# Two gate blocks kept on the chip, keys turned ahead of state products, and norms in two halves of the tokens

### Which function is being tuned?

```python
def layer(x, pos, state, w):
    h = rmsnorm(x, n1)
    z, xbc, dt, q, k, vr, g, gate, xr = split(h @ w_in)
    y_ssd = ssd_group(...)        # conv, 16 heads, scan in chunks, gated norm
    y_ret = retention_group(...)  # rotary, 4 heads, scan in chunks, norm
    y_lru = rglru_group(...)      # conv, gated linear recurrence
    x = x + concat(y_ssd, y_ret, y_lru) @ w_out
    return x + peer_ffn(rmsnorm(x, n2))

def chunked_scan(q, k, v, log_a, s0):   # S_t = exp(log_a_t) S_{t-1} + k_t^T v_t,  y_t = q_t S_t
    ...

def peer_ffn(x, wq, keys, u_tab, v_tab):
    # 8 heads choose 16 of 128 x 128 experts by two sets of 128 keys
    act = gelu(einsum('td,ted->te', x, u_tab[idx]))
    return einsum('te,ted->td', gate * act, v_tab[idx])
```

### What does the change do?

Three things change. **Gates:** only the first four of six blocks of gates go to HBM (`NSTORED`); the fifth and sixth stay in the two `stage` buffers, which no longer share their place with `gt` and `W`. `gt` is smaller, its second buffer lies in `blk`. `gating` multiplies in two instructions, one with the loaded gates and one with those in `stages`. SyncE waits for the stores of four blocks, and in addition for the last gate product. **Chunks:** the keys of the next chunk are turned before the states of this one are computed, and the states come after all outputs; they use banks 0, 1 and 6, once VectorE has read the next chunk's inputs from there, and the gate matrices of the recurrence use 2 to 5. **Norms:** each norm works the second half of the tokens (260 to 519) and then the first one, with root, reciprocal and products for each half. In the norms that follow an expert part, squares too go by halves, and only those of the first half wait for `add_rows`. TensorE's units start with the second half. The five small loads of the next layer are issued ahead of the gathers of this one.

```diff
+NSTORED = NB - 2
...
-        gt = [take((NB * TG * BT,)).rearrange("p (n c) -> p n c", n=NB) for _ in range(2)]
+        top[0] = CHOICE + 2 * KEYS * BT
         W = [take((TG, DENSE)) for _ in range(2)]
+        GW = NSTORED * TG * BT
+        gt_flat = [take((GW,)), blk.rearrange("p a b -> p (a b)")[:, 0:GW]]
...
                         for c in range(2):
-                            sp.wait_ge(g_out[c], 16 * (NB // 2) * (l + 1))
+                            sp.wait_ge(g_out[c], 16 * (NSTORED // 2) * (l + 1))
                             apart(sp)
+                        sp.wait_ge(g_mm, NQ * (l + 1))
...
                 pool.wait_ge(w_free, (l + 1) * (NT + 16) + RING)
                 apart(pool)
+                if l + 1 < DEPTH:
+                    load_small(l + 1)
                 pool.wait_ge(q_at, 2 * l + 1)
...
+            def norm_sums(m):
+                late = m % 2 == 0 and m > 0
+                base, bank = SQUARES[m], 4 if late else 0
+                if late:
+                    pe.wait_ge(m_acc, KT * (m // 2))
+                for h in (1, 0):
+                    for k in range(KT):
+                        if late:
+                            pe.wait_ge(n_sq, base + KT * (1 - h) + k + 1)
+                        elif h == 1:
+                            pe.wait_ge(n_sq, base + k + 1)
+                        last = mm(PS[:, bank + h, 0:HALF], ones, hT[:, k, hs(h)], start=(k == 0), stop=(k == KT - 1))
+                    last.then_inc(n_ss, 1)
...
                     if c > 0:
-                        pe.wait_ge(ck_S, 6 * it)
+                        pe.wait_ge(ck_atok, 2 * it)
+                        pe.wait_ge(ck_k, it)
+                        pe.wait_ge(ck_sc, it)
+                        pe.wait_ge(ck_ye, 3 * (it - 1) + 1)
...
                 def chunk_states(c):
-                    pe.wait_ge(ck_v, 2 * it + 2)
+                    pe.wait_ge(ck_v, 2 * it + (4 if c + 1 < NCH else 2))
+                    pe.wait_ge(ck_mr, 2 * it + (3 if c + 1 < NCH else 2))
                     pe.wait_ge(ck_k, it + 1)
-                    mm(PS[:, 3, :], btok[:, 0, :], vend[c % 2][:, 0:8, :], start=True, stop=True)
-                    pe.wait_ge(ck_sc, it + 1)
-                    mm(PS[:, 2, :], btok[:, 1, :], vend[c % 2][:, 8:16, :], start=True, stop=True)
-                    pe.wait_ge(ck_ye, 3 * it + 1)
+                    for g in range(2):
+                        mm(PS[:, g, :], btok[:, g, :], vend[c % 2][:, 8 * g:8 * g + 8, :], start=True, stop=True)
...
                     outputs(c, 2)
-                    chunk_states(c)
                     outputs(c, 3)
                     if c + 1 < NCH:
                         turned_keys(c + 1)
+                    chunk_states(c)
...
             def norm(m, ready, base):
+                late = m % 2 == 0 and m > 0
+                for h in (1, 0) if late else (None,):
+                    for k in range(KT):
...
+                        if h == 0:
+                            act.wait_ge(y_add, 2 * m - 1 + k // 4)
+                        o = slice(0, T) if h is None else hs(h)
+                        A(hT[:, k, o], xT[:, k, o], ACT.Square).then_inc(n_sq, 1)
+                    if late and h == 1:
+                        root(2 * m, 1)
+                if not late:
+                    root(2 * m, 1)
+                root(2 * m + 1, 0)
...
             def norm(m, w_col):
-                dve.wait_ge(n_rt, m + 1)
-                own.then(dve.reciprocal(rs, rs))
-                for k in range(KT):
-                    stt(hT[:, k, :], xT[:, k, :], w_col[:, k:k + 1], rs, ALU.mult, ALU.mult).then_inc(n_h, 1)
+                for h in (1, 0):
+                    dve.wait_ge(n_rt, 2 * m + 2 - h)
+                    own.then(dve.reciprocal(rs[:, hs(h)], rs[:, hs(h)]))
+                    for k in range(KT):
+                        stt(hT[:, k, hs(h)], xT[:, k, hs(h)], w_col[:, k:k + 1], rs[:, hs(h)], ALU.mult, ALU.mult).then_inc(n_h, 1)
...
-                    for e in range(TG):
-                        tt(W[b][:, e, :].rearrange("p (n c) -> p n c", c=BT), W[b][:, e, :].rearrange("p (n c) -> p n c", c=BT),
-                           gt[b][:, :, e * BT:(e + 1) * BT], ALU.mult).then_inc(m_w, 1)
+                    Wn = W[b].rearrange("p e (n c) -> p e n c", c=BT)
+                    tt(Wn[:, :, 0:NSTORED, :], Wn[:, :, 0:NSTORED, :], gt[b], ALU.mult).then_inc(m_w, 1)
+                    if i == 0:
+                        dve.wait_ge(g_cp, NQ * (l + 1))
+                    tt(Wn[:, :, NSTORED:NB, :], Wn[:, :, NSTORED:NB, :], stages[:, :, TG * i:TG * i + TG, :].rearrange("p n e c -> p e n c"),
+                       ALU.mult).then_inc(m_w, 1)
```

More of the change, by code:

```diff
@@ L284, in decoder_step @@
         top[0] = CHOICE
-        stage = [take((KEYS, BT)) for _ in range(2)]
+        stages = take((2, KEYS, BT))
+        stage = [stages[:, b, :, :] for b in range(2)]
         Ah = [take((4, 128)), take((4, 128)), hT[:, 0:4, 0:TT], hT[:, 4:8, 0:TT]]
         Bh = [take((4, 128)), take((4, 128)), blk[:, 0:4, :], blk[:, 4:8, :]]
-        top[0] = CHOICE
-        gt = [take((NB * TG * BT,)).rearrange("p (n c) -> p n c", n=NB) for _ in range(2)]
+        top[0] = CHOICE + 2 * KEYS * BT
         W = [take((TG, DENSE)) for _ in range(2)]
+        GW = NSTORED * TG * BT
+        gt_flat = [take((GW,)), blk.rearrange("p a b -> p (a b)")[:, 0:GW]]
+        gt = [g.rearrange("p (n e c) -> p e n c", n=NSTORED, e=TG) for g in gt_flat]
         PS = ctx.enter_context(nc.psum_tensor("PS", [128, 8, 512], F32))
@@ L687, in sums @@
                 return last
+            def norm_sums(m):
[11 more added lines that the diff above has]
+                    last.then_inc(n_ss, 1)
             def unit(l, g, s, b, k0, k1, src, first=True, final=True, normed=None):
                 pe.wait_ge(ld_w[s], (l * (UNITS // RING) + g) * 16 + 16)
-                for h in range(2):
+                for h in (1, 0):
                     for k in range(8):
-                        if normed is not None and h == 0:
-                            pe.wait_ge(n_h, normed + k + 1)
+                        if normed is not None:
+                            pe.wait_ge(n_h, normed + (1 - h) * KT + k + 1)
                         last = mm(PS[:, 2 * b + h, 0:HALF], ring[:, s, k, :], src[:, k0 + k, hs(h)],
@@ L870, in _ @@
                     for h in range(2):
-                        last = mm(PS[:, 6 * j + h, 0:HALF], blk[:, 4 * j + i, :], P[:, XR + i, hs(h)], start=True, stop=True)
+                        last = mm(PS[:, 2 + 2 * j + h, 0:HALF], blk[:, 4 * j + i, :], P[:, XR + i, hs(h)], start=True, stop=True)
                     last.then_inc(lr_p, 1)
@@ L990, in _ @@
                 feature_rows(1)
-            sums(hT, 0, n_sq, 2 * DEPTH * KT).then_inc(n_ss, 1)
+            norm_sums(2 * DEPTH)
         @block.scalar
@@ L997, in _, with root @@
             own = Order(act, a_seq)
+            def root(n, h):
+                act.wait_ge(n_ss, n + 1)
+                A(rs[:, hs(h)], PS[:, (4 if n > 1 and n // 2 % 2 == 0 else 0) + h, 0:HALF], ACT.Sqrt, bias=eps[:, 0:1], scale=1.0 / D).then_inc(n_rt, 1)
             def norm(m, ready, base):
-                for k in range(KT):
-                    if base + k + 1 > 0:
-                        act.wait_ge(ready, base + k + 1)
-                    A(hT[:, k, :], xT[:, k, :], ACT.Square).then_inc(n_sq, 1)
-                act.wait_ge(n_ss, m + 1)
-                A(two(rs), halves(0), ACT.Sqrt, bias=eps[:, 0:1], scale=1.0 / D).then_inc(n_rt, 1)
+                late = m % 2 == 0 and m > 0
+                for h in (1, 0) if late else (None,):
+                    for k in range(KT):
+                        if base + k + 1 > 0:
+                            act.wait_ge(ready, base + k + 1)
+                        if h == 0:
[7 more added lines that the diff above has]
+                root(2 * m + 1, 0)
             act.wait_ge(ld_x, 32)
@@ L1138, in _ @@
                     act.wait_ge(lr_p, 8 * l + n + 1)
-                    A(two(hT[:, 4 * j + i, :]), halves(6 * j), ACT.Sigmoid,
+                    A(two(hT[:, 4 * j + i, :]), halves(2 + 2 * j), ACT.Sigmoid,
                       bias=col[:, (C_BA, C_BI)[j] + i:(C_BA, C_BI)[j] + i + 1]).then_inc(lr_a, 1)
@@ L1253, in _ @@
                     dot_gelu(g)
-            act.wait_ge(y_add, 4 * DEPTH)
             norm(2 * DEPTH, m_acc, (DEPTH - 1) * KT)
```

52 lines of the change are left out of this document (29 added, 23 removed).

### Where does the old version spend its time?

One profiled execution on the slowest core, in us unless ns is written; L12 is line 12 of the kernel. 1 busy time (PEld: TensorE's weight loads), 2 busy tenths in 40 slices (PEclk: granted clock), 3 DMA queues, 4 the chain that ended last, 5 costly groups with the idle time before them and its releaser, 6 DMA issues. The chain is left out here.

```text
span 4056.0 us, 45227 instructions
## 1 busy us (share of the span) xinstructions
PE 3822.1 (94%) x16358; PEld 2904.6 (72%) x16358; DVE 2572.1 (63%) x5037; ACT 782.8 (19%) x1641; POOL 1626.3 (40%) x1942
## 2 busy tenths in 40 slices
PE   7999799999999997999999986999999999889997
PEld 6888578755556665888878875887555566578886
DVE  4744753489998874454557447435899978734545
ACT  1201510111115640000012025001111166300000
POOL 2432223423333355666434322333333343556662
PEclk9998899999999998999999988999999999999999
DMA  6977358978888999999769762788888899999995
GB/s 229 341 268 290 109 189 290 322 287 313 316 318 327 375 388 345 367 374 373 299 238 352 269 244 78 259 296 294 305 310 315 314 345 381 384 345 371 379 364 221
DMA packets 406352, 1235.63 MB, mean 305 GB/s; under 512 B 43936, under 2 KB 125952, under 8 KB 405488
## 3 DMA queue, kind: packets, MB, share of 16 engines
q0 software_dynamic: 205472, 703.21, 47.5%
q1 hardware_dynamic: 146736, 482.78, 32.5%
q10 hardware_dynamic: 53952, 47.19, 3.5%
HBM read 995.63 MB, written 237.39 MB: 304 GB/s over the span
## 5 line engine op out<-in xcount | busy, mean ns | idle before, releaser
L932 PE MATMUL PS<-hT,AR 128*128 128x392 f32 x4096 | 1364.3, 493 | 4.1 <-issue 4.1
L932 PEld LDWEIGHTS PS<-hT,AR 128*128 128x128 f32 x4096 | 774.0, 190 | 555.9 <-ACT AR L1181 4.5
L973 PE MATMUL PS<-AR 128*128 128x264 f32 x4096 | 923.4, 389 | 66.9 <-DVE AR L1686 59.6
L973 PEld LDWEIGHTS PS<-AR 128*128 128x128 f32 x4096 | 784.3, 192 | 205.9 <-issue 60.8
L696 PE MATMUL PS<-hT,ring 128*128 128x260 f32 x3840 | 858.9, 386 | 13.5 <-DVE hT L1269 10.2
L696 PEld LDWEIGHTS PS<-hT,ring 128*128 128x128 f32 x3840 | 735.1, 192 | 130.4 <-issue 11.8
L615 POOL DMA_INDIRECT AR<-v_tab,AR x312 | 352.5, 1130 | 585.7 <-DVE AR L1653 536.5
L1291 DVE STREAM_TRANSPOSE AR<-AR 128x1024 f32<-128x1024 f32 x228 | 279.0, 1237 | 414.5 <-DMA AR<-u_tab 285.4
L1653 DVE SCALAR_TENSOR_TENSOR AR<-AR 128x1024 f32<-128x1024 f32 x308 | 395.2, 1283 | 21.6 <-DMA AR<-v_tab,AR 3.9
L1686 DVE TENSOR_TENSOR AR<-AR 128x264 f32<-128x264 f32 x256 | 93.8, 428 | 482.4 <-DMA AR<-hidden 482.4
L615 POOL DMA_INDIRECT ring<-v_tab,AR x200 | 224.4, 1122 | 395.5 <-DVE AR L1653 368.7
(11 more groups left out here) (261 smaller groups left out, 3222.0 us busy)
## 6 DMA issues: line engine op xcount, KB each, us to landing
AR<-u_tab SPq DMA_DIRECT2D x64, 2048.0 KB, 12.8
AR<-v_tab SPq DMA_DIRECT2D x64, 2048.0 KB, 11.9
AR<-u_tab POOLq DMA_DIRECT2D x248, 512.0 KB, 6.7
u_rows<-AR POOLq DMA_DIRECT2D x448, 256.0 KB, 6.4
ring<-w SPq DMA_DIRECT2D x152, 512.0 KB, 6.5
hidden<-AR SPq DMA_DIRECT2D x64, 784.0 KB, 15.4
gates<-AR ACTq DMA_DIRECT2D x12, 2816.0 KB, 38.0
AR<-gates SPq DMA_DIRECT2D x64, 528.0 KB, 13.1
```

Source lines behind the costliest of these rows:

```text
L932: last = mm(PS[:, i % 4, 0:SIDE], U[j % 2][:, e, k, :], hT[:, k, T - SIDE:T], start=(k == 0), stop=(k == KT - 1))
L973: last = mm(PS[:, d, 0:DENSE], V[b][:, e, d * 128:(d + 1) * 128], W[b][:, e, :], start=(i == 0 and e == 0), stop=(i == NTG - 1 and e == TG ...
```

### How fast was the old version?

| | |
|---|---|
| median of 3 runs | 4064.13 us (4060.08 to 4076.44) |
| profiled execution | 4057.99 us, span 4056.0 us |
| TensorE busy | 3822.1 us, 94% of the span |
| VectorE, ScalarE, GpSimd busy | 63%, 19%, 40% |
| HBM | 995.63 MB read, 237.39 MB written |
| gate stores | 12 of 2816 KB |
| loads of a tile in the second expert part | gates 528 KB, hidden 528 KB, V 2048 KB (64 of each) |

### Did it help?

Change in run time: -1.5%.

The median is 4002.0 us (4001.5 to 4011.9) against 4064.1, a ratio of 0.985 (0.983 to 0.9875, the 95% interval, as behind the ratios below): 62 us, or 1.5%, faster. Measured again beside later experiments the ratio was 0.9865 (0.9845 to 0.9885), 54 us. Forecast were 4009.7 and 54.4 us off. The profiled execution took 4002.0 us, span 4000.2; 56.0 us less than the one before.

What follows compares the result with a forecast made beforehand. TensorE, busy 94% of the span, bounds the kernel; its waits are what is left to win. 13 + 1 + 9.6 + 6.8 + 8 + 5 + 11 = 54.4 us off 4064.13 gives 4009.7, range 3972 to 4034.

Steps and rivals of the forecast that it cites:

- hand-over: From U products to V products, TensorE's wait for VectorE's gating shrinks by 6.5 us a layer, 13 in all.
- chunks: Turning the next keys before the states gains 1.6 us at each of three turns a layer, 9.6 in all.
- loads of V: Lighter gate loads shorten TensorE's 7.2 us of waits for V tiles by 1 us.
- norm of layer 1: At the start of layer 1, working the norm in halves gains 8 us (6 to 10).
- These cancel (+0.8) ... I take 2: Before the V products, 8.6 us relief from a removed store against 9.4 of loads pulled forward; missing fifth block gives 2.
- fourth rival: Queues take turns, so the relief of 2 at the hand-over goes: 4.3 us a layer, 4014 us; chance 0.17.
- first rival: Row loop fully follows the DMA relief, TensorE hardly waits at the hand-over: up to 28 us a layer, 3967; chance 0.17.
- second rival: Wait at chunks moves from keys to states (0.5 us a turn), each norm loses 2 us: 4026; chance 0.15.
- ScalarE's earlier copies: At the turns between chunks, ScalarE copying the keys earlier might raise the gain from 1.8 to about 2.2 us.
- The sign named for failure: At the chunks, TensorE's 34.6 us wait at L793 coming back at L809 would show the forecast wrong.
- slower restart: At layer 1's first projection, up to 2 us taken off a gain of 9.8, leaving 8.
- the third: DMA-bound row loop, pushed out by loads pulled forward, loses upstream gains; only the last norm stays: 4066 us; chance 0.06.

Runs made afterwards that it cites:

- gates_alone: The kernel before with only the two blocks of gates kept on the chip: 4054.9 us, ratio 0.9983.

### Why the prediction came out as it did

The total is right to 8 us and lies in the range. Of its terms those of the norms are near, and the other three are mis-sized, in both directions. So the nearness of the total is in part luck: the hand-over fell short by 6 to 8 us, and the V products and chunks together made up for it.

| term | forecast | measured in the stage |
|---|---|---|
| hand-over, two layers | 13 | 4.7 between the two profiles, 2 x 3.4 = 7 by the means |
| loads of V | 1 | V products 469.8 to 466.8 us in the mean: 6 |
| chunks | 9.6 | 10.8 and 11.1, 13.9 (alone) |
| last norm | 6.8 | 4.8 to 6.5 |
| norm of layer 1 | 8 | 8.3 to 9.7 |
| norm of layer 0 | 5 | 5.4 to 6.1 |
| mid norms | 11 | 10.5 |

**The hand-over.** Right: the store's wait is gone, gating follows the last row at once (5.1 us), and the row loop is next. Wrong is "These cancel (+0.8) ... I take 2". Of the loads pulled forward, 9.4 in the working, V measured 4.6 (its share by bytes was 5.0) and tile 1's gates and hidden 0.5; tile 0's were not tried. The two stores, 8.6 + 2 in the working, measured 2.5, in longer packets. 5.1 - 4.6 - 0.5 + 2.5 = 2.5, where 2.1 and 2.6 lie between the two profiles and 3.4 between the means. So relief was overpriced: in the two profiles the last rows came 2.9 us later after the last U product, not 1.2 earlier. Multiplying a queue's time per MB by a whole store takes all of the freed time for the rows; that the other full queue, here q1, takes its part of it fits the counts below, but was not tried by itself.

Of the prices named ahead, the fourth rival's is the nearest for this term (4.3 a layer). Its mechanism has more rows behind it now: 832 packets on q0 beside 826 on q1 after the change, as 788 beside 791 on q10 in the earlier trace rows. That is what "DMA: Bandwidth & Descriptors" of the Trainium skill (section Queues, rings and completion order) says of an engine that goes round its queues packet by packet; these counts agree. Whether the small packets of the stores cost the rows by count rather than by bytes, no run here shows.

**The first rival** asked whether TensorE could follow the U products at once. It could, but not by relief: the experiments that moved VectorE's gating and ScalarE's activations brought the wait to 6 us, while the row that the gating stood behind ended 33.5 us after the last U product, later than the 26.1 of the changed kernel.

**The chunks.** The steps of a turn came out as worked: keys early, states after the inputs, a wait ahead of the additions of 1.3 to 1.5 in five turns of six (3.0 in the one with the lower clock), 9.35 in place of 11.17. Three things were missed. The working had VectorE turn its table tile without a wait; in most turns it waits 1.2 us or more for an earlier tile's store, so a turn gave 0.6 in the mean, not 1.6: nearly the 0.5 of the second rival, for another reason. ScalarE's earlier copies, priced at 0.4 in a side clause, go with decays 1.5 to 1.7 us shorter. That the copies are the cause of 1.0 of it is read from the rows, not tried by itself. And at the end of the stage ScalarE's wait for the last tile's store grew by 1.7 us a layer. So the term came out near its 9.6 by steps of other sizes. The sign named for failure, time of L793 coming back at L809, did appear (14.0 us at L844), and yet the stage got shorter: here VectorE's loop is the bound, and TensorE's idle time only changes its name.

**The norms.** 30.8 forecast, 32.1 between the two profiles, 28 to 32 alone. The layer-1 norm gave 9.7 between the two profiles and not 8, as the "slower restart" did not come: the first projection started at +15.6, as worked (15.5).

**The V products.** 3 us a layer shorter, where 0.5 was taken. The waits for V tiles hardly fell (7.2 to 7.0). Between the two profiles TensorE's busy time there fell by 2.1 and 1.4 us for the same products (463.5 to 461.4, 462.2 to 460.7); what made them faster stays open. The second rival fell with the norms, the third with the sign of the change.

### What carries over to other kernels?

When a late transfer is removed, price what its place is given to: work pulled forward onto a full set of DMA engines costs its share, and the engine's program order may be what really holds the consumer. Look for instructions that wait for nothing late but stand behind some that do; moving them won more here than the change's own part at this place. Where a stage is bound by one engine's loop, price an edit by that loop's period, not by another engine's idle time, and ask which buffer is overwritten next before an instruction is moved later.

### What was not expected of the hardware?

Between the two profiles the granted clock rose where waits went. Windows of the layer-1 norm before and after (start and end, us, busy time and count of each engine, granted clock, DMA share, GB/s):

```profile
2024.00:2050.00 26.00, 18.78 (x73) 11.29 (x72) 14.25 (x17) 6.55 (x11) 6.96 (x13) 0.87 0.32 110
```

```profile
1995.00:2011.20 16.20, 15.32 (x74) 9.65 (x72) 12.70 (x24) 5.13 (x12) 2.20 (x4) 1.00 0.34 131
```

About the same products took 18.78 us at 0.87 and 15.32 at 1.00, that is, with a part of them at 1.2 GHz before and all at 2.4 GHz after, when TensorE had stood still for 0.9 us at a time and not for 2.0 and 5.2. But only one part of it holds in all kernels. The 16-column product behind the wait of 5.2 us took 8.7 to 9.1 us in the three kernels that keep this norm as it was, and 7.2 where the wait is gone. The sums behind the wait of 2.0 took 8.97 us before and 7.28 in `gates_alone`, after the same wait:

```profile
2026.78 8.97 PE L686 MATMUL PS<-hT,C 128*128 128x260 f32 x32 [2.04 <-ACT hT L1004]
...
2025.69 7.28 PE L692 MATMUL PS<-hT,C 128*128 128x260 f32 x32 [2.04 <-ACT hT L1010]
```

So removing the long wait paid twice, by 1.5 to 1.9 us; what the sums gained on top comes and goes between executions without the change. In the chunks of layer 0 (403 to 500 us before, 394 to 485 after) the mean granted clock went from 0.81 to 0.87 as well. Beside it, the units took 344.5 to 357.5 us over all these kernels for the same products, a spread wider than most edits here are worth.
